# Splitting one chunk of weights earlier, moving small copies and table loads, and taking the last norm in token halves

### Which function is being tuned?

```python
# before each mixer and feed-forward
hn = modulate(h, norm_g[i, n], shift, scale)          # rmsnorm, gain, shift

# forgetting attention
proj = h @ w_in                                       # q, k, v and the gate logits
log_f = jax.nn.log_sigmoid((f_logit + b_f).astype(f32))
F = lax.cumsum(log_f, axis=1).transpose(0, 2, 1)

# gated feed-forward
up = h @ w_up
a, b = jnp.split(up, 2, axis=-1)                      # conv over tokens on a, silu, times b

# end of the second block
x = x + jnp.einsum("bsd,de->bse", merged, w_out[l])
return rmsnorm_2(x, norm_f_g)
```

### What was edited?

The low part of the value weights (`fox_v0`) is subtracted before the gate chain; their high part, and that of the third chunk of both feed-forwards, is copied by ScalarE in two halves between the normalized tiles. TensorE spreads the norm's factor into two PSUM banks, and ScalarE copies one of them to `sq`. Table loads are moved to earlier places, and the gate chain gets one table set. Ahead of the second feed-forward the sums of the squares come after products 0, 2 and 3 and the spread after product 4, with one more buffer for squares; its second chunk's low part is subtracted behind the root. The last chunk of `mix_out` and the last norm are computed for tokens 0 to 255 and 256 to 511 one after the other, with eight stores in place of four.

```diff
+    def late_square(m):
+
+        return (sq, nt, hn, nt)[m // 2][:, m % 2]
 
...
-            sp.wait_ge(norm_t, NTILE["out"] + m + 2)
-            sp.dma_start(out[m * P:(m + 2) * P].rearrange("(m p) t -> p m t", p=P), fin[:, m:m + 2]).then_inc(out_saved, 16)
-        sp.wait_ge(out_saved, 64)
+        for half in range(2):
+            tokens = half_of(half)
+            for m in range(0, DT, 2):
+                sp.wait_ge(norm_t, NTILE["out"] + DT * half + m + 2)
+                sp.dma_start(out[m * P:(m + 2) * P, tokens].rearrange("(m p) t -> p m t", p=P), fin[:, m:m + 2, tokens]).then_inc(out_saved, 16)
+        sp.wait_ge(out_saved, 128)
...
                 mm = pe.transpose(ps[:, 7, t * P:(t + 1) * P], rcol[:, t:t + 1].to_broadcast([P, P]), ident[:])
+            if name in AHEAD:
+                for t in range(QBLK):
+                    mm = pe.transpose(ps[:, 6, t * P:(t + 1) * P], rcol[:, t:t + 1].to_broadcast([P, P]), ident[:])
             if name in SECOND:
...
         def beside_ffn1(k):
 
-            if k in (1, 4):
+            if k in (0, 2):
                 for m in range(4):
-                    m += k // 4 * 4
+                    m += 2 * k
                     pe.wait_ge(sq_ready, SQ["ffn1"] + m + 1)
                     p = slice(32 * (m % 4), 32 * (m % 4) + 32)
-                    mm = pe.matmul(ps[p, 7], ones[:, 0:32], square_buf(m), start=m < 4, stop=m >= 4)
+                    mm = pe.matmul(ps[p, 7], ones[:, 0:32], late_square(m), start=m < 4, stop=m >= 4)
                 mm.then_inc(part_sum, 1)
-            elif k == 5:
+            elif k == 3:
                 pe.wait_ge(part_out, 2)
                 for t in range(QBLK):
                     mm = pe.matmul(ps[:, 7, t:t + 1], ssq[:, t * P:(t + 1) * P], ones[:, 0:1], start=t == 0, stop=t == QBLK - 1, skip_group_check=True)
                 mm.then_inc(stat_done, 1)
-            elif k == 6:
+            elif k == 4:
                 norm_spread("ffn1")
 
         def ahead_of_norm(name):
...
                 pe.wait_ge(fw_lo, 1)
+                pe.wait_ge(rs_ready, 2)
                 for k in range(DT):
                     pe.wait_ge(xl, XTILE["mix1"] + k + 1)
...
+
+        def half_sum(half, tile, start=False, stop=False):
+
+            for t in range(2):
+                at_token = half * (S // 2) + t * P
+                mm = pe.matmul(ps[:, 7 - half, t:t + 1], tile[:, at_token:at_token + P], ones[:, 0:1], start=start and t == 0,
+                               stop=stop and t == 1, skip_group_check=True)
+            return mm
+
+        def sums_but_last(half):
+
+            if half == 0:
+                pe.wait_ge(ssq_ready, SSQ["out"] + DT - 2)
+                pe.wait_ge(norm_t, NTILE["out"])
+            half_sum(half, ssq, start=True)
+            pe.wait_ge(sq_ready, SQ["out"] + DT - 2 + 2 * half + 1)
+            half_sum(half, sq[:, 0])
+
+        def last_sum(half):
+
+            pe.wait_ge(sq_ready, SQ["out"] + DT - 2 + 2 * half + 2)
+            half_sum(half, sq[:, 1], stop=True).then_inc(stat_done, 1)
+
+        def half_spread(half):
+
+            pe.wait_ge(rstd_ready, NIDX["out"] + 1 + half)
+            for t in range(2):
+                mm = pe.transpose(ps[:, 7 - half, t * P:(t + 1) * P], rcol[:, 2 * half + t:2 * half + t + 1].to_broadcast([P, P]), ident[:])
+            mm.then_inc(rstd_out, 1)
+
+        n = FIRST["mix_out"] + 3
+        j, b = n // 2, n % 2
+        chunk_ready(j, b)
+        for half in range(2):
+            tokens = half_of(half)
+            for r in range(2):
+                bank = ps[:, 4 * half + r, 0:S // 2]
+                for k in range(DT):
+                    w = slice(k * 256 + r * P, k * 256 + (r + 1) * P)
+                    mm = three(bank, w_hi[:, b, w], w_lo[:, b, w], mg_hi[:, k, tokens], mg_lo[:, k, tokens], k == 0, k == DT - 1)
+                    if k == DT - 1:
+                        mm.then_inc(done[b], 1)
+                    if half and (r, k) == (0, 4):
+                        sums_but_last(0)
+                        last_sum(0)
+                    elif half and (r, k) == (1, 0):
+                        half_spread(0)
+                    elif half and (r, k) == (1, 5):
+                        sums_but_last(1)
+        last_sum(1)
+        half_spread(1)
 
 
...
 
-        def norm(name, dst_hi=None, width=D, shift=None, behind_root=None):
+        def third_chunk(first):
+
+            n = first + 2
+
+            def beside(m):
+                if m in (3, 5):
+                    w = slice(1024 * (m // 4), 1024 * (m // 4) + 1024)
+                    if m == 3:
+                        act.wait_ge(raw_in[n % 2], n // 2 * 16 + 16)
+                        weights_free(act, n // 2, n % 2)
+                    ins = A(w_hi[:, n % 2, w], raw[:, n % 2, w], ACT.Copy)
+                    if m == 5:
+                        ins.then_inc(split_hi, 1)
+            return beside
+
...
+        def norm(name, dst_hi=None, width=D, shift=None, behind_root=None, beside=None):
             i = NIDX[name]
-            act.preload_act_table(ACT.Sqrt)
+            if name not in AHEAD and name != "in2":
+                act.preload_act_table(ACT.Sqrt)
             if i:
                 act.wait_ge(stat_done, i)
             else:
@@ -1154,10 +1235,13 @@
                 A(stdc[:, 4:8], stdc[:, 4:8], ACT.Sqrt, bias=epsc[:, 0:1], scale=1.0 / D).then_inc(var2_ready, 1)
             if behind_root:
                 behind_root()
-            rounded(name, dst_hi, shift)
+            rounded(name, dst_hi, shift, beside)
 
         def rounded(name, dst_hi, shift=None, beside=None):
 
+            if name in AHEAD:
+                act.wait_ge(rstd_out, NIDX[name] + 1)
+                A(sq[:, 0], ps[:, 6], ACT.Copy).then_inc(rs_ready, 1)
             if dst_hi is not None:
                 for m in range(dict(NORMS)[name]):
                     act.wait_ge(norm_t, NTILE[name] + m + 1)
...
             glu_out(n // 2, n % 2, i)
+        act.preload_act_table(ACT.Sqrt)
         layer("s5_out", residual("ffn0"))
...
                     act.wait_ge(fixed, 6 + r)
                     A(fq[:, r], fq[:, r], ACT.Identity, bias=rcol[:, 6 + r:7 + r], scale=HD ** -0.5).then_inc(evac[FIRST["fox_q0"] % 2], 1)
+                act.preload_act_table_set("natural_log_exp_and_others")
                 act.wait_ge(f_dve, 1)
                 A(fg[:, 1], fg[:, 0], ACT.Abs).then_inc(f_act, 1)
                 act.wait_ge(f_act, 1)
                 A(fg[:, 1], fg[:, 1], ACT.Exp, scale=-1.0).then_inc(f_act, 1)
                 act.wait_ge(f_act, 2)
                 A(fg[:, 2], fg[:, 1], ACT.Ln, bias=1.0).then_inc(f_act, 1)
-                layer("fox_k0", copy_out(fk))
+                layer("fox_k0", copy_out(fk), early=True)
                 layer("fox_v0", rows_out(fv))
                 act.preload_act_table(ACT.Exp)
 
...
                 def square_of(m):
-                    if m == 4:
+                    if m == 6:
                         act.wait_ge(part_sum, 2)
-                    A(square_buf(m), h[:, m], ACT.Square).then_inc(sq_ready, 1)
-
+                    A(late_square(m), h[:, m], ACT.Square).then_inc(sq_ready, 1)
+
+                act.preload_act_table(ACT.Sqrt)
                 act.wait_ge(gain_ready, 3)
                 high(0)
...
                 split_next(FIRST["up10"])
-                act.preload_act_table(ACT.Sqrt)
                 act.wait_ge(part_sum, 3)
                 A(ssq[:], ps[:, 7], ACT.Copy).then_inc(part_out, 1)
                 act.wait_ge(stat_done, NIDX["ffn1"])
                 A(stdc[:, 0:4], ps[:, 7, 0:4], ACT.Sqrt, bias=epsc[:, 0:1], scale=1.0 / (32 * D)).then_inc(std_ready, 1)
-                rounded("ffn1", xn_hi, 3)
+                rounded("ffn1", xn_hi, 3, beside=third_chunk(FIRST["up10"]))
             else:
-                norm("ffn0", xn_hi, shift=1, behind_root=lambda: split_next(FIRST["up00"]))
+                norm("ffn0", xn_hi, shift=1, behind_root=lambda: split_next(FIRST["up00"]), beside=third_chunk(FIRST["up00"]))
             tiles = sum(HALVES) * l
             for hf, nf in enumerate(HALVES):
 
...
-                        if ahead and r == 0:
-                            split(j + 1, 0)
-                            act.preload_act_table(ACT.Silu)
                         if ahead:
                             act.wait_ge(fixed, (9 if l else 2) + r)
                             A(apad[r][:, 2:S + 2], sil[:, r], ACT.Identity, bias=rcol[:, 4 + r:5 + r]).then_inc(evac[0], 1)
                         else:
                             act.wait_ge(done[0], done_value(j, r))
                             A(apad[r][:, 2:S + 2], ps[:, r], ACT.Copy).then_inc(evac[0], 1)
-                    if not ahead:
+                    if ahead:
+                        act.preload_act_table(ACT.Silu)
...
                         residual(squares, 1)(j, b, i * 2 + b)
 
+                if squares:
```

(85 more changed lines are left out.)

### Where does the old version spend its time?

One profiled execution on the slowest core, in us unless ns is written; L12 is line 12 of the kernel. 1 busy time (PEld: TensorE's weight loads), 2 busy tenths in 40 slices (PEclk: granted clock), 3 DMA queues, 4 the chain that ended last, 5 costly groups with the idle time before them and its releaser, 6 DMA issues.

```text
span 1722.3 us, 25545 instructions
## 1 busy us (share of the span) xinstructions
PE 1649.3 (96%) x9816; PEld 1320.9 (77%) x9816; DVE 1103.5 (64%) x1727; ACT 732.7 (43%) x1110; POOL 93.4 (5%) x135
## 2 busy tenths in 40 slices
PE   5979999999999998999999999999999999999997
PEld 2768888888888876777667888888887778876786
DVE  8899898665566875565657554455785564567443
ACT  4423434332233453444455332333546774655331
POOL 0063210000000000000000000000000000000000
PEclk9989999999999999999999999999999999999998
DMA  8342763434433535342322222322222211211231
GB/s 351 104 114 76 256 246 109 158 129 165 157 142 124 166 134 179 116 139 95 107 80 98 97 80 91 122 97 70 100 98 74 74 60 58 86 56 38 97 112 49
DMA packets 49432, 202.49 MB, mean 118 GB/s; under 512 B 8208, under 2 KB 13168, under 8 KB 35648
## 3 DMA queue, kind: packets, MB, share of 16 engines
q1 hardware_dynamic: 36064, 154.52, 25.9%
q0 software_dynamic: 13280, 46.77, 8.0%
HBM read 196.38 MB, written 4.23 MB: 116 GB/s over the span
## 4 chain that ended last, share of the span: by engine, by line
PE 76%; DVE 9%; ACT 6%; issue 5%; DMA 2%; POOL 1%; SPq 1%; DVEq 0%; ACTq 0%; POOLq 0%
PE ps L557 23%; PE ps L559 22%; PE ps L558 22%; ACT w_hi L1084 2%; PE ps L716 2%; PE ps L729 2%; PE ps L741 2%; DVE w_lo L1620 2%; PE ps L884 1%; DMA ada<-in_ada_k 1%; ACT pw L1206 1%; DMA adaw<-in_ada_w 1%; DVE xn_lo L1784 1%; DVE hn L1792 1%; DVE nt L1792 1%
## 5 line engine op out<-in xcount | busy, mean ns | idle before, releaser
L557 PE MATMUL ps<-xn_hi,w_lo 128*128 128x512 f32 x1248 | 498.0, 399 | 6.1 <-DVE w_lo L1620 3.0
L559 PE MATMUL ps<-xn_hi,w_hi 128*128 128x512 f32 x1248 | 486.8, 390 | 0.0
L558 PE MATMUL ps<-xn_lo,w_hi 128*128 128x512 f32 x1248 | 486.3, 390 | 0.0
L1620 DVE TENSOR_TENSOR w_lo<-raw,w_hi 128x2048 fp32r<-128x2048 f32 (+3 forms) x143 | 305.8, 2140 | 190.7 <-ACT w_hi L1084 190.5
L1084 ACT ACTIVATE w_hi<-raw 128x2048 fp32r<-128x2048 f32 (+3 forms) x144 | 257.7, 1789 | 160.6 <-PE ps L559 150.8
L557 PEld LDWEIGHTS ps<-xn_hi,w_lo 128*128 128x128 f32 x1248 | 234.4, 188 | 64.3 <-issue 13.8
L559 PEld LDWEIGHTS ps<-xn_hi,w_hi 128*128 128x128 f32 x1248 | 234.3, 188 | 49.9
L558 PEld LDWEIGHTS ps<-xn_lo,w_hi 128*128 128x128 f32 x1248 | 234.7, 188 | 44.6
L557 PE MATMUL ps<-act_hi,w_lo 128*128 128x512 f32 x352 | 136.9, 389 | 0.0
L558 PE MATMUL ps<-act_lo,w_hi 128*128 128x512 f32 x352 | 136.9, 389 | 0.0
L559 PE MATMUL ps<-act_hi,w_hi 128*128 128x512 f32 x352 | 136.9, 389 | 0.0
(11 more groups left out here) (443 smaller groups left out, 2502.2 us busy)
## 6 DMA issues: line engine op xcount, KB each, us to landing
raw<-in_weights SPq DMA_DIRECT2D x95, 1024.0 KB, 4.9
adaw<-in_ada_w POOLq DMA_DIRECT2D x64, 512.0 KB, 4.7
raw<-in_weights SPq DMA_DIRECT2D x18, 768.0 KB, 4.2
raw<-in_weights SPq DMA_DIRECT2D x16, 640.0 KB, 3.8
ada<-in_ada_k SPq DMA_DIRECT2D x8, 1024.0 KB, 17.9
rot<-in_ada_w POOLq DMA_DIRECT2D x16, 512.0 KB, 5.1
fbias<-f_dram SPq DMA_DIRECT2D x16, 256.0 KB, 4.1
raw<-in_weights SPq DMA_DIRECT2D x8, 512.0 KB, 3.4
```

Of the source, the lines that this page charges most:

```text
L557: pe.matmul(bank, lo_w, hi_x, start=start, stop=False)
L558: pe.matmul(bank, hi_w, lo_x, start=False, stop=False)
L559: return pe.matmul(bank, hi_w, hi_x, start=False, stop=stop)
L1620: V.tensor_tensor(lo, src, f32(hi), ALU.subtract).then_inc(split_lo, 1)
```

### How long did it take before?

| | |
|---|---|
| median of 3 runs | 1722.94 us (1721.9 to 1725.59) |
| profiled execution | 1723.97 us, span 1722.3 us, granted TensorE clock 0.989 |
| TensorE (PE) busy | 1649.3 us, 96% |
| VectorE (DVE) busy | 1103.5 us, 64% |
| ScalarE (ACT) busy | 732.7 us, 43% |
| GpSimd (POOL) busy | 93.4 us, 5% |
| chain that ended last | PE 76%, DVE 9%, ACT 6%, issue 5%, DMA 2% |

### What was expected?

TensorE, busy 96% of the span, was taken to bound the kernel, so only its standing still could be won. Terms 3.6 + 2.5 - 0.2 + 1.1 = 7.0 us gave 1716 us, range 1713 to 1720.5.

### What happened to the run time?

New time over old: 0.9936, so faster.

The changed kernel takes 1712.56 us, the median of four runs from 1711.74 to 1715.26. Beside it the kernel before took 1724.01 us. The ratio is 0.9936, with a 95% interval from 0.9924 to 0.9949, so 0.64% or about 11 us are gained. The forecast was 1716 us.

What follows compares the result with a forecast made beforehand.

Steps and rivals of the forecast that it cites:

- 4.1 us of wait: Forgetting-attention projections: TensorE waits 4.1 us for the value weights' low part; with the early subtraction they are ready before it asks.
- extra transposes: Forgetting-attention projections: four more transposes cost about 0.44 us, leaving a gain of 3.6 us.
- The sum ahead of the second feed-forward: Before the second feed-forward: table load, buffer wait and copy leave the path, spread comes earlier; 2.5 us gained.
- the copy moved off VectorE: Before the second feed-forward: a 0.6 us copy no longer stands in front of the third chunk's subtraction on VectorE.
- The moved subtraction: Before the second feed-forward: the second chunk's subtraction, moved, takes back 2.2 us of the gain.
- The first feed-forward: Before the first feed-forward: TensorE hardly waits, so the extra transposes lose about 0.2 us.
- The end: Last chunk and norm in halves: about 2.9 us follow the last spread, less costlier products, sums and spreads; 1.1 us gained.
- The rival named ahead: Attention stage gives back 3.6 us, moved subtraction delays norm tiles, split ending costs 2 us: about 1724 us; no separate chance.
- the attention term: Forgetting-attention projections: value weights ready early gain 3.6 us after extra transposes, and the attention stage should keep it.

### Why was the prediction too cautious?

The main cause of the gain is that TensorE no longer stands still for 4.1 us in front of the value product: the low part of the value weights is subtracted ahead of the gate chain, and one table set makes that chain 2.6 us shorter. On the kernel before, the edits to this stage alone (the early subtraction, its high part copied between the tiles, the one table set) took 1716.88 us, a ratio of 0.9958, which is 7.2 of the 11 us. In the traces they shorten the stretch from the attention norm to the first weight copy of the attention stage by 7.9 us, from 58.98 to 51.09.

The subtraction and the chain overlap. With both as before, the changed kernel lost 4.8 us by the ratio of the times; with only the subtraction late it lost 1.0 us (interval from 1.7 us faster to 4.0 slower), with only the two table loads back 2.2 us (0.5 faster to 5.2 slower). In the traces the stretch grew by 5.8, 4.9 and 1.4 us. The shorter chain alone already cut the stop from 4.1 to 1.5 us. How the gain divides between the two stays open.

The prediction gave this step 4.1 us of wait less 0.44 us of extra transposes, 3.6 us. Both of these terms were right: the wait was 4.06 us and is gone, and the extra transposes cost 0.4. The step that failed is the price of the wait: it was taken at its length alone, and the following stage was held to merely keep the gain. The stretch gave 7.5 us, or 7.0 against a second profile of the kernel before. Two costs stood behind the wait:

- **The clock.** Behind the 4.1 us in which TensorE stood still, the granted clock was at 0.50, that is 1.2 GHz, for about 3.4 us (a mean of 0.78 over 7.6 us), and the first half of the value product took 7.6 us where 5.8 to 6.0 are needed: 1.6 to 1.8 us. In three profiles with this wait (two of the kernel before, one of the changed kernel with the subtraction put back late) the fall is there; in the five profiles with a wait of 1.5 us or none it is not. The Trainium skill, in "TensorE: Matmul & The Clock Gate", section "What's actually happening", says that a gate sets the clock by how busy the array has lately been. The three falls behind a stop of 4.1 us agree with it; a like fall beside the latent norm, told below, comes with no wait ahead of it. The profile before held this number, in the window of the value product, and it was not put in the sum.
- **The softmax start.** VectorE has to finish modulation products, for which it waits on loads, before it can start on the scores. Before, the last of these began at 666.8 us and the value product ended at 663.2; after, 655.8 and 657.5. From the end of the value product to the next common weight copy the kernel before took 13.3 us (663.15 to 676.45) and the changed one 11.2 (657.53 to 668.77), 2.1 us less. TensorE's waits for the softmax in this stretch were 1.8 and 1.2 us in the two profiles of the kernel before and none in the changed one; with the subtraction late but the chain short they were 2.8, with only the two table loads back in the chain 1.2. This part is the least certain. It rests on when loads land: with both the subtraction and the table loads as before they landed 2 us sooner than in the kernel before, and there were no such waits.

Together 4.1 + 1.6 + 2.1 - 0.4 makes 7.4 us of the 7.5 that the traces show.

The sum ahead of the second feed-forward, 2.5 us, held: 2.9 us were gained in the traces. With the sooner sums undone 2.7 of them went. What was off is the split of it: the copy moved off VectorE was counted at 0.6 us, but the second spread that serves it lies ahead of the first tile and takes most of this back. The moved subtraction does lie in front of the tiles (2.23 us from 893.89), as forecast, and the first tile is still the sooner one by 2.8 us than with the old sums.

The first feed-forward was put at a loss of 0.2 us. Everything up to the attention norm is 0.2 us shorter, with the same 361.8 us from this feed-forward's norm to the attention norm. The start of the attention norm scatters from 616.2 to 617.6 us over all profiles, so no gain or loss is shown here.

The end was put at 1.1 us and gave 1.2, but not as reckoned. The first profile of the kernel before shows 1.7 us, of which 0.5 belong to a fall of the clock to 1.2 GHz ahead of its last transposes (1.11 us in place of 0.65) that a second profile of the same kernel does not have. The last eight tiles took 3.2 us, not 2.9, and are done only 0.45 us sooner against a common mark. The prediction's own terms, 2.45 us gained on the tiles less 0.6 and 2.7 for the products and sums, need about 2 us more from the shorter squares and adds, which it did not price. What it left out is the last store: from the last tile to the end the old ending takes 3.4 us and the new one 2.7, probably because the last store moves half as many bytes, which no run tested alone. That the number came out near is luck. The end of the changed kernel (start us, us, engine, line):

```profile
1704.00 0.61 PE L1092 MATMUL ps<-ones,sq 128*128 128x1 f32 x4 [0.97 <-ACT sq L1704]
...
1705.63 3.22 DVE L2558 SCALAR_TENSOR_TENSOR fin<-h,par,ps 128x256 f32<-128x256 f32 x8 [0.53 <-PE ps L1114]
```

The rival named ahead, that the attention stage would give back its gain and that the split ending would cost 2 us, did not come: the stage gave more than its wait. The measured 1712.56 us lies just below the range of 1713 to 1720.5, because of the attention term, 3.6 us in the sum and 7.0 to 7.5 in the traces. No run undid the split ending by itself; its 1.2 us are read from traces with the old ending and the new one.

### What carries over to other kernels?

Price a stop of the bounding engine at more than its length: look in the windows right behind it whether the clock is lower, and add the time that the next product takes above its twin at full clock. Then look at what the other engines wait for before the next stage can begin; an engine held in a serial chain also starts the stage's loads and its first work late. Moving a ready piece of work ahead of a latency chain removes all of these at once; a shorter chain removes part of the same stop, so the two gains do not add up. Moving a copy to another engine gains only what its new feed does not cost.

### What did the runs show that was not expected?

- The stop of 4.1 us was followed by 3.4 us at 1.2 GHz each of the three times; the stop of 1.5 us was not.
- The same fall of the clock, 3.4 us and about 1.6 us of loss, stands beside the latent norm, between 1443 and 1457 us, in seven of the eight profiles, and not in the first one of the kernel before. TensorE has no wait ahead of it, only many one-column products (24 in 2.7 us from 1449.95 us in the second profile of the kernel before, where the clock falls at about 1453). What decides whether it comes stays open; it moves a comparison of two single traces by 1.6 us, more than the gain at the end. A profile of each kernel is not enough for a gain of this size.
- A load of a function table took 1.28 us and no more: the next activation starts 0.02 us behind it, and with two loads put back the chain's wait rose from 2.02 to 4.58 us, by 2 x 1.28. The Trainium skill, in "ScalarE: Activation LUTs", section "What ACT_TABLE_LOAD costs", gives about 2.66 us for every switch, a drain of 1.38 us included. The measurement decides here: an estimate by that figure is 5.3 us for the two loads, and they cost 2.56.
